# First products made of x times the norm's weights, with the tokens' deviations applied to each bank as it is emptied

## What was changed

x times the norm's weight is split directly (`split_gained_act`, `split_gained_dve`): the high part on ScalarE, the low part in one VectorE instruction. The deviations are made later, after the fifth column, with the squares of the last 128 tokens; their broadcast on TensorE stands at the third piece. The banks of GLA_IN, FOX_IN and AB_GATES get a deviation: T banks are multiplied by `rstd` on VectorE, and for silu ScalarE then works in place on `stage`; N banks are copied by ScalarE with a scale per token. The first piece's first half makes its high-weight products before the low weights are needed. The turning of the parameter vectors moves ahead of the last tokens; the gated linear attention uses `acc` in place of `rstd` for its own roots.

```diff
-            r.deviation = JOINTS[SCALED[n]]["devs"] + 1 if n in SCALED else None
+            r.deviation = JOINTS[SCALED[n]]["devs"] + 1 if n in SCALED else 1 if n in (GLA_IN, FOX_IN, AB_GATES) else None
...
+    def first_products(pe, r, hi, lo, extra):
+
+        def product(m, k, ws, hs, start):
+            nc.tensor.matmul(pg[m][:, :], ws[:, 0, k * r.pitch + m * P:k * r.pitch + (m + 1) * P], hs[:, k, :], start=start, stop=False)
+
+        pe.wait_ge(hi_ready, 1)
+        for k in range(r.pk):
+            pe.wait_ge(extra["ready"][0], extra["ready"][1] + k + 1)
+            for m in range(2):
+                if k == 0:
+                    pe.wait_ge(last_copied, m + 1)
+                product(m, k, whi, hi, k == 0)
+                product(m, k, whi, lo, False)
+        pe.wait_ge(lo_ready, 1)
+        for k in range(r.pk):
+            for m in range(2):
+                product(m, k, wlo, hi, False)
...
+        if n == 0 and part == 0:
+            first_products(pe, r, hi, lo, extra)
+            return
+        if n == 2 and part == 0:
+            first_deviations_pe(pe)
...
-    def split_norm_dve(dve, x, xn, gain, hi, lo):
...
+    def split_gained_dve(dve, x, gain, hi, lo):
+
+        for kt in range(KT):
+            if kt % 4 == 0:
+                columns_copied(dve, kt)
+                dve.wait_ge(xt_ready, turned(kt // 4, GROUPS))
             dve.wait_ge(nh_ready, kt + 1)
...
+            nc.vector.scalar_tensor_tensor(out=lo[:, kt, :], in0=x[:, kt, :], scalar=col(gain, kt), in1=hi[:, kt, :].bitcast(F32),
+                                           op0=ALU.mult, op1=ALU.subtract).then_inc(h_ready, 1)
+            if kt == 0:
+                copy_group(dve, NTOK - 1, 2)
+            if kt % PK == PK - 1 and kt // PK < EARLY:
+                split_lo(dve, kt // PK)
...
+            if kt == 10:
+                dve.wait_ge(rs_ready, 1)
+                nc.vector.tensor_copy(rstd[:, :], pm[0][:, :]).then_inc(cols_ready, 1)
...
+    def split_gained_act(act, x, gain, hi):
         for kt in range(KT):
...
+            if kt % 4 == 0:
+                columns_copied(act, kt)
+                act.wait_ge(acc_done, KT // NTOK * (kt // 4 + 1))
+            nc.scalar.activation(hi[:, kt, :], x[:, kt, :], ACT.Copy, scale=col(gain, kt)).then_inc(nh_ready, 1)
+            if kt % PK == PK - 1 and kt // PK < EARLY:
+                split_hi(act, kt // PK)
+            if kt == 1:
+                last_columns(act, NTOK - 1)
+            if kt == 4:
+                token_squares(act, NTOK - 1)
+                first_deviations(act)
...
-            run(nc.scalar.activation(rstd[:, :], pm[0][:, :], ACT.Ln, scale=1.0 / GDV, bias=eps[:, 0:1]))
-            nc.scalar.activation(rstd[:, :], rstd[:, :], ACT.Exp, scale=-0.5).then_inc(gsd_ready, 1)
+            run(nc.scalar.activation(acc[:, :], pm[0][:, :], ACT.Ln, scale=1.0 / GDV, bias=eps[:, 0:1]))
+            nc.scalar.activation(acc[:, :], acc[:, :], ACT.Exp, scale=-0.5).then_inc(gsd_ready, 1)
```

More of the change, by code:

```diff
@@ L749, in pool_operands @@
         if extra["joint"] is not None and extra["joint"]["two"] and r is extra["first"] and i == 1 and q == 4:
-            pool.wait_ge(xn_ready, 2 * KT)
+            pool.wait_ge(xn_ready, KT)
             store_x(pool, XA["xa"], 2)
@@ L844, in finish_sp @@
             sp.wait_ge(nh_ready, Y_HALF_MADE[t])
-            sp.wait_ge(xn_ready, 2 * KT + 2 * (t + 1))
+            sp.wait_ge(xn_ready, KT + 2 * (t + 1))
             sp.dma_start(out[0, t * P:(t + 1) * P, :], Y_SLOTS[t]).then_inc(raw_in[t], 16)
@@ L848, in finish_sp, with columns_copied @@
             sp.wait_ge(raw_in[t], at_slot[t] + 16)
-    def split_norm_dve(dve, x, xn, gain, hi, lo):
-        def sub(kt):
-            dve.wait_ge(nh_ready, kt + 1)
[L854 to L870, removed]
+    def columns_copied(eng, kt):
+        if kt < 4 * GROUPS:
+            eng.wait_ge(xt_ev, GROUPS * (NTOK - 1) + kt // 4 + 1)
+        else:
+            eng.wait_ge(last_copied, NTOK)
@@ L871, in split_norm_dve @@
             if kt == 5:
-                dve.wait_ge(cols_ready, 1)
                 nc.vector.tensor_tensor(gains_two[:, :], cols[:, COL["final_norm_g"]:COL["final_norm_g"] + KT],
                                         cols[:, COL["norm_a"]:COL["norm_a"] + KT], ALU.mult)
[L875 to L879, removed]
+            if kt == 10:
+                dve.wait_ge(rs_ready, 1)
+                nc.vector.tensor_copy(rstd[:, :], pm[0][:, :]).then_inc(cols_ready, 1)
@@ L894, in turned @@
     def turned(t, c):
-        return 4 * t + c + 1
-    VECTORS_TURNED = turned(NTOK - 1, GROUPS) + 1
+        return 4 * t + c + 1 + t // (NTOK - 1)
+    VECTORS_TURNED = turned(NTOK - 2, GROUPS) + 1
     masks_in, MASKS_IN = tokens_moved[0], 64
@@ L936, in turn_in_pe, with first_deviations_pe @@
                 ins.then_inc(s5_ct, 1)
[L937 to L942, removed]
+            if t == NTOK - 2:
+                pe.wait_ge(consts_in, 16 * NCONST)
+                pe.wait_ge(s5_th, 2)
+                for r in range(2):
+                    w = min(NROWS - r * P, P)
+                    ins = nc.tensor.transpose(pm[3][:, r * P:r * P + w], rows[:w, r, :], ident[:w, :w])
+                ins.then_inc(xt_ready, 1)
+    def first_deviations_pe(pe):
         pe.wait_ge(xt_ev, GROUPS * (NTOK - 1) + 1)
@@ L953, in last_columns, with token_squares @@
                              pg[t][:, :].rearrange("p (k t) -> p k t", k=4), ACT.Copy).then_inc(last_copied, 1)
+    def token_squares(act, t):
+        act.wait_ge(tokens_moved[t], 16)
+        nc.scalar.activation(XT["x_junk"][:, t * D:(t + 1) * D], XT["x_tok"][:, t, :], ACT.Square,
+                             accum_out=rstd_col[:, t:t + 1]).then_inc(acc_done, KT // NTOK)
     def turn_in_act(act):
[L956 to L961, removed]
         nc.scalar.preload_act_table_set(LOG_EXP)
@@ L965, in turn_in_act, with first_deviations @@
         load_vectors(act, VECTORS_BY_SP, len(VECTORS))
-        for t in range(NTOK):
-            square(t)
+        for t in range(NTOK - 1):
+            token_squares(act, t)
+            if t:
+                last_columns(act, t - 1)
+        last_columns(act, NTOK - 2)
+    def first_deviations(act):
         act.wait_ge(acc_done, KT)
-        run(nc.scalar.activation(rstd_col[:, :], rstd_col[:, :], ACT.Ln, scale=1.0 / D, bias=eps[:, 0:1]))
+        serial(act, act_seq)(nc.scalar.activation(rstd_col[:, :], rstd_col[:, :], ACT.Ln, scale=1.0 / D, bias=eps[:, 0:1]))
         nc.scalar.activation(rstd_col[:, :], rstd_col[:, :], ACT.Exp, scale=-0.5).then_inc(sd_ready, 1)
-        split_hi(act, 0)
-        last_columns(act, 0)
+        act.wait_ge(sd_ready, 1)
     def parameters_act(act):
@@ L989, in turn_in_dve @@
         for t in range(NTOK):
-            for c in range(GROUPS if t < NTOK - 1 else 1):
+            if t == NTOK - 1:
+                dve.wait_ge(xt_ready, VECTORS_TURNED)
+                vec.tensor_copy(cols[:, :NROWS], pm[3][:, :NROWS]).then_inc(cols_ready, 1)
+                dve.wait_ge(cols_ready, 1)
+            for c in range(GROUPS if t < NTOK - 1 else 2):
                 copy_group(dve, t, c)
@@ L999, in turn_in_dve @@
                 vec.tensor_scalar(s(S_LR), s(S_LR), -1e-4, None, ALU.min).then_inc(s5_th, 1)
[L1000 to L1005, removed]
     def store_x(pool, x, n):
@@ L1484, in gla_dve @@
                 vec.scalar_tensor_tensor(out=V0["g_o"][:, e, :], in0=pm[2 + e][:, :], scalar=col("head_g", 2 * h + e),
-                                         in1=rstd[:, :], op0=ALU.mult, op1=ALU.mult).then_inc(gf_ready, 1)
+                                         in1=acc[:, :], op0=ALU.mult, op1=ALU.mult).then_inc(gf_ready, 1)
             yield
@@ L2323, in turn_c @@
         def turn_c(sl):
+            pe.wait_ge(cols_ready, 2)
             pe.wait_ge(s5_in, 16 * PREP_LOADS * (sl + 1))
@@ L2953, in _ @@
         act.wait_ge(cols_ready, 1)
-        split_norm_act(act, XB["xb_n"], A["a_hi"])
+        split_gained_act(act, XB["xb"], "ab_norm_g", A["a_hi"])
         beside(prep_act(act), PREP_STEPS, act, act_piece, GLA_IN, 5)
@@ L2985, in _ @@
         turn_in_dve(dve)
-        split_norm_dve(dve, XB["xb"], XB["xb_n"], "ab_norm_g", A["a_hi"], A["a_lo"])
+        split_gained_dve(dve, XB["xb"], "ab_norm_g", A["a_hi"], A["a_lo"])
         beside(prep_dve(dve), PREP_STEPS, dve, dve_piece, GLA_IN, 4)
```

## The computation

```python
def rms_norm(x, g):
    xf = x.astype(jnp.float32)
    y = xf * lax.rsqrt(jnp.mean(xf * xf, axis=-1, keepdims=True) + EPS)
    return (y * g.astype(jnp.float32)).astype(x.dtype)
...
def layer_ab(x, norm_g, w_in, alpha_up, alpha_b, head_g, f_b, w_out):
    h = rms_norm(x, norm_g)
    g_q, g_k, g_v, g_lr, g_gate, f_q, f_k, f_v, f_f, f_gate = jnp.split(h @ w_in, split_idx, axis=-1)
    ...
    return x + jnp.concatenate([o_gla, o_fox], axis=-1) @ w_out
```

## Baseline

| | |
|---|---|
| median of 3 runs | 3348.77 us (3345.07 to 3349.68) |
| profiled execution | 3345.38 us, span 3343.6 us |
| PE (TensorE matmul) busy | 3292.7 us, 98% |
| PEld (TensorE weight load) busy | 2664.5 us, 80% |
| DVE (VectorE) busy | 1612.0 us, 48% |
| ACT (ScalarE) busy | 1317.8 us, 39% |
| POOL (GpSimd) busy | 497.5 us, 15% |

### Its profile

The page is one execution under the profiler, slowest core; times in us unless marked ns, Lnnn a source line. Parts: engine busy times, 40 slices in busy tenths (PEclk is TensorE's granted clock), DMA queues, the critical chain, the costliest instruction groups (busy, mean ns, idle before and its releaser), DMA issues.

```text
span 3343.6 us, 42196 instructions
## 1 busy us (share of the span) xinstructions
PE 3292.7 (98%) x16615; PEld 2664.5 (80%) x16615; DVE 1612.0 (48%) x2696; ACT 1317.8 (39%) x2028; POOL 497.5 (15%) x753
## 2 busy tenths in 40 slices
PE   8999999999999999999999999999999999999999
PEld 6887777888888888888888777788878788777887
DVE  7995454435244545344344656543424344455443
ACT  5443443443233333433342736433323333355433
POOL 0001112322110000111331011121000111110220
PEclk9999999999999999999999999999999999999999
DMA  7775334546348887544335443453434654433642
GB/s 230 245 249 186 119 102 125 160 141 220 119 158 242 224 227 177 195 145 145 120 107 181 121 139 110 145 196 120 145 92 118 198 158 120 136 114 105 204 155 104
DMA packets 280677, 526.13 MB, mean 157 GB/s; under 512 B 64561, under 2 KB 99832, under 8 KB 276384
## 3 DMA queue, kind: packets, MB, share of 16 engines
q1 hardware_dynamic: 226112, 344.07, 34.8%
q0 software_dynamic: 54032, 179.27, 15.7%
q10 hardware_dynamic: 336, 0.09, 0.0%
HBM read 409.19 MB, written 114.15 MB: 157 GB/s over the span
## 4 chain that ended last, share of the span: by engine, by line
PE 88%; DVE 5%; ACT 2%; issue 2%; DMA 2%; POOL 0%; SPq 0%; DVEq 0%; ACTq 0%; POOLq 0%
PE pg L735 75%; PE pm L1522 2%; PE pm L1551 2%; PE pg L679 1%; PE pm L1538 1%; DMA mx_g<-zt 1%; ACT whi L406 1%; PE pm L1241 1%; DVE wlo L412 1%; PE pm L2647 0%; PE pg L724 0%; PE pm L2636 0%; PE pm L2652 0%; DVE s_tp L2524 0%; DVE s_L L2511 0%
## 5 line engine op out<-in xcount | busy, mean ns | idle before, releaser
L412 DVE TENSOR_TENSOR wlo<-raw,whi 128x1024 fp32r<-128x1024 f32 x521 | 654.7, 1261 | 1191.9 <-ACT whi L406 1190.1
L406 ACT ACTIVATE whi<-raw 128x1024 fp32r<-128x1024 f32 x524 | 549.3, 1052 | 1048.4 <-PE pg L735 1021.4
L735 PE MATMUL pg<-a_hi,whi 128*128 128x512 f32 x1824 | 728.6, 399 | 9.2 <-DVE a_lo L854 4.3
L735 PE MATMUL pg<-a_hi,wlo 128*128 128x512 f32 x1824 | 712.3, 391 | 0.0
L735 PE MATMUL pg<-a_lo,whi 128*128 128x512 f32 x1824 | 711.0, 390 | 0.0
L735 PE MATMUL pg<-b_hi,whi 128*128 128x512 f32 x1504 | 597.9, 398 | 6.6 <-DVE stage L614 3.3
L735 PE MATMUL pg<-b_hi,wlo 128*128 128x512 f32 x1504 | 587.5, 391 | 0.0
L735 PE MATMUL pg<-b_lo,whi 128*128 128x512 f32 x1504 | 587.2, 390 | 0.0
L735 PEld LDWEIGHTS pg<-a_hi,whi 128*128 128x128 f32 x1824 | 343.1, 188 | 85.7 <-issue 11.5
L735 PEld LDWEIGHTS pg<-a_hi,wlo 128*128 128x128 f32 x1824 | 342.7, 188 | 73.5
L735 PEld LDWEIGHTS pg<-a_lo,whi 128*128 128x128 f32 x1824 | 343.5, 188 | 69.7 <-issue 2.4
(11 more groups left out here) (485 smaller groups left out, 3840.0 us busy)
## 6 DMA issues: line engine op xcount, KB each, us to landing
raw<-in_l_w_in SPq DMA_DIRECT2D x168, 512.0 KB, 3.7
raw<-in_ab_w_in SPq DMA_DIRECT2D x112, 512.0 KB, 3.8
zt<-stage POOLq DMA_DIRECT2D x143, 256.0 KB, 3.6
raw<-in_c_w_in SPq DMA_DIRECT2D x64, 512.0 KB, 5.0
raw<-in_l_w_out SPq DMA_DIRECT2D x64, 512.0 KB, 3.7
raw<-in_ab_w_out SPq DMA_DIRECT2D x32, 512.0 KB, 4.2
raw<-in_glu_w SPq DMA_DIRECT2D x32, 512.0 KB, 4.3
raw<-in_c_w_out SPq DMA_DIRECT2D x32, 512.0 KB, 3.7
```

Of the source, the lines that this page charges most:

```text
L406: nc.scalar.activation(used(whi, n), used(raw, n), ACT.Copy).then_inc(hi_ready, 1)
L412: nc.vector.tensor_tensor(low_parts(n), used(raw, n), used(whi, n).bitcast(F32), ALU.subtract).then_inc(lo_ready, 1)
L735: ins = nc.tensor.matmul(pg[m][:r.rows(m), :r.cols()], lhsT, rhs, start=(kt == 0 and n_pass == 0), stop=(kt == r.kts - 1 and n_pass == 2))
```

## On the chip

The edit hardly moved the run time (+0.31%).

The changed kernel takes 3356.10 us (median of 9 runs, 3352.30 to 3358.94), the kernel before 3345.95 us (9 runs beside them, 3342.46 to 3349.68). The ratio is 1.0031 with a 95% interval of 1.0023 to 1.0040: the change costs about 10 us. Its profiled span is 3354.3 us against 3343.6 us.

The account below looks back on a forecast made before the run. The prediction took TensorE to bound the kernel nearly everywhere. It summed -5 us at the start, +5.5 on VectorE and +1 in the later two phases to near zero: 3349 us, range 3340 to 3360.

Parts of the forecast that it names:

- the case that was given 0.3: Whole kernel: the changed kernel comes out slower than the kernel before; chance 0.3.
- same: Whole kernel: the time stays as before, the gain and the prices summing to near zero; chance 0.5.
- The start: First products need neither squares nor deviations, so begin near 18.7 us; TensorE gains 4 to 6 us, less about 1 for the broadcast.
- VectorE's price: At 240 to 260 us, eight banks multiplied by VectorE instead of copied by ScalarE add 8 x 0.69 = 5.5 us to its chain.
- A block's first products may wait, and 4 to 8 us are given back: Banks come free only in VectorE's order, so a block's first products may wait; this gives back 4 to 8 us.
- The later two phases: After the first phase, VectorE has room for its evictions; 1 us was put there.
- The other side: VectorE's evictions fall into its waits for ScalarE and cost nothing; the start's gain stays, 3343 us; faster was given 0.2.

## Looking back

### Why the range held and the sum did not

The forecast was no change (3349 us, from a gain of 5 at the start, a price of 5.5 on VectorE and 1 later), in a range of 3340 to 3360 us. The kernel became 10.2 us slower (3345.95 to 3356.10 us, ratio 1.0031): a small change, but clear of the noise, and in the case that was given 0.3, if "same" meant a sum near zero; the forecast did not say how small a change still counts as none. The time lies inside the range because the range was wide: its upper end left room for 11 us more than the sum, and the price was about 15 us where the sum had 6.5. That much was luck.

**The main cause.** VectorE, which now multiplies the 13 transposed banks of the first phase (four of `fq`, one of `lr`, eight of `q`) out of PSUM, is the second bottleneck of that phase: it makes the state-space tables that TensorE needs. With these banks copied by ScalarE, and all else as in the changed kernel, the time was 3340.10 us, 4.8 us under the kernel before; the 13 evictions therefore cost about 15 us. With the evictions put into the kernel before, whose start is the old one, they cost 13.8 us.

The traces show where. In the changed kernel TensorE waited 13.1 us for banks that VectorE had yet to empty and 1.8 us for tables; with ScalarE's copies it waited 0.8 us for banks, which ScalarE empties there, and 4.0 us for tables. The two longest waits, 6.52 and 5.22 us, were for banks that were full but stood behind table steps in VectorE's program. After both, TensorE ran at the lower level of its clock (granted 0.50 from 73.3 to 77.5 and from 192 to 196 us): 23 products at about 0.43 us from start to start instead of 0.23, an estimate of 4.6 us. Waits (10.1 us more) and slow products make 14.7 of the 16.3 us by which the gated linear attention begins later; the other 1.6 us arose at the start.

Part of this price is VectorE's added work, whatever it is tied to: 13 multiplies of 0.69 us at the same places, tied to no bank, took 8.3 us over the kernel with ScalarE's copies, then as waits for tables (9.9 us against 4.0) and a lower clock after them. The other 6.6 us come with the tie to the banks; the intervals of the two kernels only just part.

**The start: right in direction, near in size.** A gain of 4 to 6 us less 1 us for the broadcast was forecast; the sum took 5 and left that 1 us out. In the profile of the changed kernel the first block ended 3.1 us earlier than before (its last transposes start at 66.16 instead of 69.25 us). In that of the kernel whose 13 banks ScalarE copies it ended 4.7 us earlier (64.58 us), and over the whole time that kernel gained 4.8 us. The first product came at 20.06 us, not at 18.7, because ScalarE waited 1.15 us for a copied column group and then split two columns before the first weights: TensorE's wait of 2.19 us is for `whi`, the weights' high part.

**VectorE's price: the right mechanism, mis-sized.** This is the step that failed. It counted eight of the 13 banks, at 5.5 us, beside the busy tables, and put the first five at nothing without a reason. The eight alone cost 4.7 us as work, near the estimate, and 8.9 us with their banks (the intervals of these two runs overlap, so the split for the eight stays open). The first five cost 6.1 us more. VectorE was busy only 8.99 of 20 us from 40 to 60 us, but its low share of busy time did not help: it stood waiting for ScalarE, 5.98 us of it in one wait for the weights' high part, and when TensorE ended the first block at 66.3 us VectorE had table steps ahead of the eviction in its program until 72.45 us.

**"A block's first products may wait, and 4 to 8 us are given back": half of the truth.** The waits came where they were expected, at the ends of blocks, but the amount was about 15 us. The forecast named late banks and priced only the added work; the work alone took 8.3 us, and with the tie to the banks it was some 15.

**The later two phases: small, as said.** 1 us was set aside; in the profiles the lag behind the kernel before is 11.2 us when the gated linear attention begins, 11.4 us when the forgetting attention begins, and 10.7 us at the end. So VectorE's evictions and ScalarE's silu in place cost TensorE about 0.2 us in the phase between, and nothing that the traces show afterwards.

**The other side.** The forecast named 3343 us if VectorE's evictions fell into its own waits. There were hardly any to fall into: with ScalarE's copies VectorE waited for ScalarE 1.3 us in all between 72 and 192 us, where the evictions lie, and 28.0 us only after 260 us. The 13 multiplies that were put there, tied to no bank, cost 8.3 of their 9.0 us. 3340.1 us is what the kernel reaches when that price is absent.

### What to carry to other kernels

Before work moves to an engine with a low overall share, look at that engine in the stage where the work lands: VectorE was busy 48% of the span, but 97% from 80 to 160 us, beside the tables, and there nearly every microsecond added to it came back as time (8.3 of 9.0 us, for 13 multiplies between 72 and 191 us). An eviction is more than its duration: on an engine with a fixed order it releases the bank only after what stands in front of it (6.52 us of TensorE's time here), and it holds up what stands behind it until the bank is full (3.39 us of VectorE's), so read what the program of that engine does at the moment when the bank is full. Moving one late release earlier may only open the next wait: with the first block's four evictions two table steps earlier, the wait of 6.52 us fell to 1.01 us and one of 6.27 us opened one block on, 12.9 us of waits for banks in all against 13.1.

### What the runs showed of the hardware that was not expected

A wait of TensorE costs more than its length, and not always the same. After the wait of 6.52 us the first products took 0.63 us each instead of 0.39, with the clock at its lower level (granted 0.50 from 73.3 to 77.5 us: 1.2 of 2.4 GHz), and the small `lr` block lasted from 73.28 to about 83 us instead of 69.61 to 77.4. At the start a wait of 2.19 us was followed by slow products in the profile of the changed kernel (granted clock 0.53 from 20 to 23.5 us), but not, after the same wait before the same products, in the profile of the kernel whose 13 transposed banks ScalarE copies (1.00), whose timeline begins so:

```profile
19.99 0.50 PE L699 MATMUL pg<-a_hi,whi 128*128 128x512 f32 x1 [2.19 <-ACT whi L406]
20.33 0.39 PE L699 MATMUL pg<-a_lo,whi 128*128 128x512 f32 x1
...
64.58 0.60 PE L2359 MATMUL pm<-ident,s_cn 128*128 128x128 f32 x4
```

That difference is most of 1.6 us at the end of the first block (66.16 against 64.58 us). These are single profiles: how often either start comes is not shown. The Trainium skill, page "TensorE: Matmul & The Clock Gate", section "Part 1: The HAM clock gate", says that TensorE's clock gate has two states, 1.2 and 2.4 GHz, and that the number of slow products at a start differs from run to run of one kernel. The traces of these two kernels, whose first products are the same, agree, with 0.63 and 0.39 us for the same instruction behind the same wait of 2.19 us.

A multiply of 128x512 took VectorE 0.681 us with one operand in PSUM and 0.692 us with both in SBUF: in this kernel reading the bank is not what makes the eviction dear. The Trainium skill, page "VectorE: DVE Perf Modes", section "Why PSUM operands drop a tier", says that a PSUM operand holds 32-bit work to the plain rate. The runs cannot show a drop, because this multiply is no faster from SBUF: 0.681 us with the PSUM operand, 0.692 us without.
